# Two model blocks on one core: the down product's first tiles in another order, a head's output in two pairs, residuals ahead of sums, gated groups on exchanged PSUM banks

## The chip, the cores and the metric

One core of a Trainium2 chip runs one program. The metric is the device time of one execution in microseconds (us). The kernel before took 2742.44 us, the median of three runs (2739.47, 2742.44 and 2748.93).

## The reference

Two model blocks run one after the other on the same 256 tokens of width 2048, in fp32. The parts that the change touches are the end of the first block, and in the second block the attention to a memory and the gated product:

```python
# end of the first block
u = causal_dwconv(h @ w_up, conv_w, conv_b)        # 2 * 5632 columns
g, val = jnp.split(u, 2, axis=-1)
x = x + gate_f * ((silu(g) * val) @ w_down)        # "up" and "down"
x = rms_norm(x, final_norm_g)
...
# second block
x = x + memory_attention(h, mem_n, w_q, w_k, w_v, w_o)   # 4 heads of 512, then "xo"
h = rmsnorm(x, ln_ffn)
x = x + (silu(h @ w_gate) * (h @ w_up)) @ w_down         # "gu" and "down2"
return rmsnorm(x, final_norm)
```

## The kernel before, in words

**One stream of halves.** All weights come as a stream of 442 tiles of 128 x 2048, each used as two halves of 128 x 1024, so 884 halves. Every half h goes through the same chain: SP's queue loads the tile into one of four slots of `raw`; ScalarE rounds it to fp32r (`hi`, line 543, into one of four slots of `w_hi`, after half h - 4 was used); GpSimd computes the rest, raw minus rounded (`low_part`, line 520, `w_lo`); TensorE multiplies with both (`half_T`, lines 1207 to 1211; `half_two`, lines 1224 and 1226; `half_N`, lines 1245 to 1249) and counts `half_used`. Activations are split in the same way into `a_hi` (ScalarE) and `a_lo` (VectorE). TensorE's order of halves is the order in which the program is written, each engine works strictly in its own written order, and semaphores alone tie the engines together. H0[name] is the number of the first half of a product: "up" starts at half 186, "down" at 362, "xq" at 556, "xo" at 588, "gu" at 620, "down2" at 796.

**Groups and banks.** A group is 512 output columns, 8 halves. PSUM has eight banks. `acc(G)` is banks 0 and 1 or banks 2 and 3, by the group's parity; `acc_two(g)` is banks 0 to 3 for even g and 4 to 7 for odd g. The first matmul of a group waits on `evac[G % 2]` until the group two before it was read out.

**End of "up", start of "down".** After the last half of group 21 of "up", ScalarE copies half of the group's sums out of PSUM (`second_sums`, line 895), VectorE adds them (line 2370) and runs the convolution (lines 2061 and 2066), which frees banks 4 to 7; ScalarE's silu (line 859) waits for that convolution, and its next `hi` stands behind the silu. "down" takes 22 steps of four halves: a step is one set of four chunks of the hidden rows (`hidden_high`, line 871, on ScalarE and `hidden_low`, line 2042, on VectorE, two slots of `a_both` in turn), two halves into `acc_two(0)` and two into `acc_two(1)`.

**Cross-attention and "xo".** For each of four heads x TensorE computes scores, transposes, and the head's output (`values_x`, line 1783: four chunks into banks 6 and 7), between halves of the running product. For heads 2 and 3 ScalarE casts the output straight into `a_hi` (`xo_high`, line 1072) and VectorE forms `a_lo` (`low`, line 1949). Halves 6 and 7 of "xo" need the chunks of head 3. Half 8 x g of "xo" starts group g; VectorE's `residual` (line 2030) adds a finished group to `res` and frees its banks; `add_up` (line 1939) sums squares that ScalarE writes (`square2`, line 563) after it has scaled the residual (`ffn_gain`, line 556).

**"gu".** Groups 0 and 1 use `acc`, that is banks 0 to 3; groups from 2 on use `acc_two(g)`, so group 2 uses banks 0 to 3 too. VectorE's `gate_rows` (line 2678), ScalarE's `gate_silu` (line 1126) and VectorE's `swiglu` (line 2686) read a group out. During group 1 TensorE transposes the residual in four quads through banks 4 to 7, and ScalarE copies them (`res_turned`, line 1131, `rt_copied`).

Of the kernel before, what the change touches and what calls it, by code (L numbers as in the profile page):

```python
# [33 lines left out]
FF = 5632  # L34
# [71 lines left out]
for _name, _n in CONST:  # L106
# [7 lines left out]
SPLITS = [("mem", 4, 1), ("mix", 4, 1), ("moba", 2, 0), ("mixs", 2, 0), ("moba2", 6, 0), ("lnmix", 4, 1),  # L114
          ("qkv", 2, 1), ("na", 8, 0), ("mla", 8, 0), ("lnmem", 4, 1), ("xo", 4, 0), ("lnffn", 4, 1)]
AL0, TMP0, _a, _t = {}, {}, 0, 0
# [70 lines left out]
def block_program(nc, stream, ada, xT, memT, vecs, consts, onehot, relb, rpb_dram, fin_row, out, rel_small,  # L187
                  rel_dram, k_dram, v_dram):
    ctx = ExitStack()
    with ctx:  # L190
# [224 lines left out]
        def _(sp):  # L415
# [79 lines left out]
            for t in range(T0["gu"], T0["gu"] + 6):  # L495
                stream_tile(t)
            sp.wait_ge(o_ready, 28)
            sp.wait_ge(ada_summed, 6)
# [32 lines left out]
        def _(act):  # L531
# [330 lines left out]
            def hidden_high(name, n):  # L862

                if name == "down":
                    act.wait_ge(hid_ready, min(2 * n + 2, 22))
                elif n <= 10:
                    for G in (G0["gu"] + 2 * n, G0["gu"] + 2 * n + 1):
                        act.wait_ge(evac[G % 2], G // 2 + 1)
                act.wait_ge(half_used, H0[name] + (2 * n - 6 if n < 2 else 4 * (n - 1)))
                quad, a = n % 11, (n % 2) * 4  # L870
                act.copy(a_hi[:, a:a + 4, :], hidden[:, 4 * quad:4 * quad + 4, :]).then_inc(hs_ready, 1)  # L871
# [8 lines left out]
            def down(name, between):  # L880

                his(H0[name] + 4, 4)
                for n in range(2, 22):
                    hidden_high(name, n)
                    his(H0[name] + 4 * n, 4)
                    between(n)

            def second_sums(name, g, i=None):

                halves = H0[name] + 8 * g + 8  # L890
                act.wait_ge(half_used, halves if i is None else i * 16 + halves)
                taken = g - 1 if name == "up" else 22 + g - 3
                if taken > 0:
                    act.wait_ge(two_added, taken if i is None else i * 2 + taken)
                act.copy(low_sums(g), acc_two(g)[:, :, 1, :]).then_inc(lc_ready, 1)  # L895

# [177 lines left out]
            for x in range(4):  # L1074
                h0 = hx + 8 * x + 8
                u = 24 + x
                his(h0 + 3, 2)
                exp_x(u)
                his(h0 + 5, 1)
                if x == 2:  # L1080
                    act.wait_ge(o_evac, 2)
                    xo_high(0, qx_r[:, 0:4, :])
                his(h0 + 6, 2)
                copies_x(u)
                if x == 2:
                    xo_high(1, qx_r[:, 4:8, :])
                his(h0 + 8, 1)
                act.wait_ge(o_ready, u + 1)
                if x < 2:
                    act.copy(qx_r[:, 4 * x:4 * x + 4, :], x_out()).then_inc(o_evac, 1)  # L1090
                else:
                    xo_high(x, x_out())
                his(h0 + 9, 2)
# [101 lines left out]
        def _(pe):  # L1195
# [18 lines left out]

            def half_two(h, g, c0, first, last, chunks_ready=None):

                for k in range(2):
                    if chunks_ready is not None:
                        pe.wait_ge(fl_ready, chunks_ready + k)
                    for f in range(4):  # L1220
                        w = slice(k * 512 + f * P, k * 512 + (f + 1) * P)
                        o = acc_two(g)[:, f]

                        pe.matmul(o, w_hi[:, h % SLOTS, w], a_both[:, c0 + k], start=first and k == 0,  # L1224
                                  stop=False, skip_group_check=True)
                        mm = pe.matmul(o[:, 0, :], w_lo[:, h % SLOTS, w], a_hi[:, c0 + k, :], start=False,  # L1226
                                       stop=last and k == 1, skip_group_check=True)
                mm.then_inc(half_used, 1)

            def group_two(name, g, i=None):  # L1230
# [4 lines left out]
                for s in range(8):  # L1235
                    wait_half(h0 + s, i, 16)
                    half_two(h0 + s, g, 2 * s, s == 0, s == 7)

# [349 lines left out]
            def down(name, hs0):  # L1588

                G, base = G0[name], H0[name]  # L1590
                outs_tok = [[acc_tok(G), acc_tok(G + 1)], [ps[:, 4:6, :], ps[:, 6:8, :]]]
                sets = [G % 2, (G + 1) % 2]

                def step(half, n, i, first, last):
# [4 lines left out]
                    for s in range(4):  # L1599
                        cg, kp = s // 2, s % 2  # L1600
                        if first and kp == 0 and half == 0:
                            pe.wait_ge(evac[sets[cg]], (G + cg) // 2)
                        if first and s == 0 and half == 0 and name == "down":
# [6 lines left out]
                        else:  # L1610
                            half_N(base_n + s, outs_tok[half][cg], par * 4 + 2 * kp, first and kp == 0,
                                   last and kp == 1)

                for half in range(2):
                    n0 = 11 * half
                    step(half, n0, None, True, False)
                    with pe.Fori(0, 5) as i:
# [154 lines left out]
            def values_x(u):  # L1772
# [19 lines left out]
            for x in range(4):  # L1792
# [31 lines left out]
            for n in range(8, 16):  # L1824
# [19 lines left out]
        def _(dve):  # L1844
# [520 lines left out]

            def both_sums(g, n, i=None):

                dve.wait_ge(lc_ready, n + 1 if i is None else i * 2 + (n + 1))
                o = acc_two(g)[:, :, 0, :]
                dve.tensor_tensor(o, o, low_sums(g), ALU.add).then_inc(two_added, 1)  # L2370
# [261 lines left out]
            for x in range(4):  # L2632
# [35 lines left out]
            def gu_sums(g):  # L2668

                return acc(G0["gu"] + g) if g < 2 else acc_two(g)[:, :, 0, :]  # L2670

            def gate_rows(g, i=None):
# [3 lines left out]
                else:  # L2676
                    both_sums(g, 22 + g - 2, i)
                dve.tensor_tensor(conv[:, g % 2, 0:2, :], gu_sums(g)[:, 0:2, :], over_chunks(row_a, 2), ALU.mult)\
# [27 lines left out]
            def token_out(q, halves, signal):  # L2706

                o = acc_tok(G0["down2"] + q) if q < 2 else ps[:, 2 * q:2 * q + 2, :]
                dve.wait_ge(half_used, halves)
# [97 lines left out]
def _layout(a):  # L2807
# [14 lines left out]
        _tiles(np.concatenate([w_in[:, 5120:5632], w_in[:, 4096:5120]], axis=1)), _tiles(w_in[:, 0:3072]),  # L2822
        _tiles(a["w_out"][0][1024:]), _tiles(a["w_out"][0][:1024]), _tiles(_pairs(up[:, :FF], up[:, FF:])), _down_tiles(a["w_down"][0]),
        _tiles(w_in2), _tiles(uq), ukv, _tiles(a["w_out_2"][0][:1024]),
# [45 lines left out]
```

## Time and profile before

| | |
|---|---|
| runs, us | 2739.47, 2742.44, 2748.93 |
| the profiled execution's own time, us | 2743.27 |
| its span, us | 2741.5 |
| mean granted TensorE clock | 0.989 |
| TensorE busy, us | 2661.9 |
| GpSimd busy, us | 2199.5 |
| ScalarE busy, us | 1253.5 |
| VectorE busy, us | 1155.7 |

The program's instructions span 2741.5 us of the profiled execution's 2743.27 us. Busy time of TensorE is the union of its matmuls. A wait is idle time of an engine just before an instruction, with what ended it. The granted clock is 1.00 at 2.4 GHz and 0.50 at 1.2 GHz.

### The profile page before, as it was taken

Reading aid. Unit: us, or ns where it says so; the run is one execution under the profiler, and the core shown is the slowest. Engines: PE = TensorE matmul, PEld = TensorE weight load, DVE = VectorE, ACT = ScalarE, POOL = GpSimd, SP = SyncE. Lnnn points to the kernel's source line nnn. Section 1 sums busy time; section 2 is a strip of 40 time slices with the busy share of each in tenths; the row PEclk is TensorE's granted clock in tenths of the full one; section 3 lists DMA queues with packets and bytes.
Section 4 is the critical chain, followed back from the end, with each engine's and each line's share of the span. In section 5 each row is a group of like instructions: output and inputs, shape, how many; then the busy total and the mean of one; then the engine's idle time right before and its main releaser. Section 6 shows DMA issues by size and latency. Waiting matters only on the chain.

```text
span 2741.5 us, 43093 instructions
## 1 busy us (share of the span) xinstructions
PE 2661.9 (97%) x16754; PEld 2393.2 (87%) x16754; DVE 1155.7 (42%) x1330; ACT 1253.5 (46%) x1496; POOL 2199.5 (80%) x889
## 2 busy tenths in 40 slices
PE   8989899998999999999999999999999999999997
PEld 8879898897888888888899988999998888888886
DVE  5676757676465554423344155611221111113223
ACT  5435344545444444444554454533444444444444
POOL 7777665686898998799889755866878888889996
PEclk9999999999999999999999999999999999999999
DMA  9997876664565656455455543543455555555553
GB/s 372 406 413 283 348 295 245 233 255 152 208 253 206 257 207 225 169 186 195 164 192 185 190 149 110 214 153 139 161 184 193 185 192 190 185 193 189 196 188 121
DMA packets 101763, 587.98 MB, mean 214 GB/s; under 512 B 11240, under 2 KB 13416, under 8 KB 45200
## 3 DMA queue, kind: packets, MB, share of 16 engines
q1 hardware_dynamic: 93888, 570.60, 56.2%
q10 hardware_dynamic: 7760, 15.74, 1.7%
q8 instruction: 86, 1.41, 0.2%
q14 instruction: 29, 0.24, 0.0%
HBM read 579.98 MB, written 8.40 MB: 215 GB/s over the span
## 4 chain that ended last, share of the span: by engine, by line
POOL 42%; issue 28%; PE 28%; POOLq 1%; DVE 1%; DMA 0%; ACT 0%; DVEq 0%; SPq 0%; ACTq 0%
POOL w_lo L520 42%; PE ps L1224 11%; PE ps L1226 5%; PE ps L1245 3%; PE ps L1247 3%; PE ps L1249 3%; PE ps L1207 1%; PE ps L1211 1%; PE ps L1209 1%; POOLq L519 0%; DVE arena L1871 0%; POOLq L523 0%; DMA arena<-ada 0%; PE ps L1820 0%; DVE res L2740 0%
## 5 line engine op out<-in xcount | busy, mean ns | idle before, releaser
L520 POOL TENSOR_TENSOR w_lo<-raw,w_hi 128x1024 fp32r<-128x1024 f32 x884 | 2199.1, 2502 | 520.3 <-ACT w_hi L543 517.5
L543 ACT CAST w_hi<-raw 128x1024 fp32r<-128x1024 f32 x884 | 923.0, 1049 | 1161.7 <-PE ps L1226 597.1
L1224 PE MATMUL ps<-a_both,w_hi 128*128 128x512 f32 x3392 | 1192.8, 398 | 16.2 <-DVE a_both L2354 7.4
L1226 PE MATMUL ps<-a_both,w_lo 128*128 128x256 f32 x3392 | 951.4, 280 | 0.0
L1224 PEld LDWEIGHTS ps<-a_both,w_hi 128*128 128x128 f32 x3392 | 640.2, 189 | 170.5 <-issue 7.8
L1207 PE MATMUL ps<-a_both,w_hi 128*128 128x256 f32 x2384 | 689.3, 289 | 19.2 <-POOL w_lo L520 8.8
L1209 PE MATMUL ps<-a_both,w_hi 128*128 128x256 f32 x2384 | 678.3, 285 | 0.0
L1211 PE MATMUL ps<-a_both,w_lo 128*128 128x256 f32 x2384 | 678.2, 284 | 0.0
L1226 PEld LDWEIGHTS ps<-a_both,w_lo 128*128 128x128 f32 x3392 | 643.1, 190 | 0.0
L1207 PEld LDWEIGHTS ps<-a_both,w_hi 128*128 128x128 f32 x2384 | 460.7, 193 | 27.2 <-POOL w_lo L520 10.8
L1209 PEld LDWEIGHTS ps<-a_both,w_hi 128*128 128x128 f32 x2384 | 460.8, 193 | 0.7
L1211 PEld LDWEIGHTS ps<-a_both,w_lo 128*128 128x128 f32 x2384 | 460.5, 193 | 0.0
L2370 DVE TENSOR_TENSOR ps<-ps,work 128x1024 f32<-128x1024 f32 x42 | 51.7, 1232 | 512.9 <-ACT work L895 512.9
L1245 PE MATMUL ps<-w_hi,a_both 128*128 128x512 f32 x616 | 245.5, 399 | 3.1 <-DVE arena L1970 1.7
L2042 DVE TENSOR_TENSOR a_both<-arena,a_both 128x1024 fp32r<-128x1024 f32 x44 | 109.0, 2477 | 321.2 <-ACT a_both L871 321.2
L1247 PE MATMUL ps<-w_hi,a_both 128*128 128x512 f32 x616 | 241.7, 392 | 0.0
L1249 PE MATMUL ps<-w_lo,a_both 128*128 128x512 f32 x616 | 241.7, 392 | 0.0
L1871 DVE SCALAR_TENSOR_TENSOR ps<-arena,small,ps 128x1024 f32<-128x1024 f32 x114 | 146.8, 1287 | 74.8 <-DMA arena<-ada 68.1
L1245 PEld LDWEIGHTS ps<-w_hi,a_both 128*128 128x128 f32 x616 | 116.8, 190 | 28.8 <-DVE arena L1970 1.9
L1249 PEld LDWEIGHTS ps<-w_lo,a_both 128*128 128x128 f32 x616 | 116.6, 189 | 24.6
L1247 PEld LDWEIGHTS ps<-w_hi,a_both 128*128 128x128 f32 x616 | 116.8, 190 | 23.7
L2402 DVE SCALAR_TENSOR_TENSOR arena<-arena,small 128x1024 f32<-128x1024 f32 x32 | 80.5, 2535 | 33.5 <-DMA arena<-ada 33.1
(230 smaller groups left out, 1534.4 us busy)
## 6 DMA issues: line engine op xcount, KB each, us to landing
raw<-stream SPq DMA_DIRECT2D x440, 1024.0 KB, 4.8
arena<-ada SPq DMA_DIRECT2D x185, 512.0 KB, 6.8
work<-ada SPq DMA_DIRECT2D x7, 512.0 KB, 5.8
arena<-memT SPq DMA_DIRECT2D x4, 512.0 KB, 9.8
k_spill<-arena ACTq DMA_DIRECT2D x4, 512.0 KB, 8.6
res<-xT SPq DMA_DIRECT2D x4, 512.0 KB, 11.0
v_spill<-arena ACTq DMA_DIRECT2D x4, 512.0 KB, 7.1
rel_rows<-rel_row ACTq DMA_DIRECT2D x4, 512.0 KB
```

Of the source, the lines that this page charges most:

```text
L520: pool.tensor_tensor(w_lo[:, h % SLOTS], raw_half(h), w_hi[:, h % SLOTS].bitcast(F32), ALU.subtract).then_inc(lo_ready, 1)
L543: act.copy(w_hi[:, base % 4], raw[:, tile_slot, (base % 2) * HALF:(base % 2 + 1) * HALF]).then_inc(hi_ready, 1)
L1207: pe.matmul(o, w_hi[:, h % SLOTS, w], a_hi[:, c0 + k, :], start=first and k == 0 and f % 2 == 0, stop=False, skip_group_check=True)
L1209: pe.matmul(o, w_hi[:, h % SLOTS, w], a_lo[:, c0 + k, :], start=False, stop=False, skip_group_check=True)
L1211: mm = pe.matmul(o, w_lo[:, h % SLOTS, w], a_hi[:, c0 + k, :], start=False, stop=last and k == 1, skip_group_check=True)
L1224: pe.matmul(o, w_hi[:, h % SLOTS, w], a_both[:, c0 + k], start=first and k == 0, stop=False, skip_group_check=True)
L1226: mm = pe.matmul(o[:, 0, :], w_lo[:, h % SLOTS, w], a_hi[:, c0 + k, :], start=False, stop=last and k == 1, skip_group_check=True)
L1245: pe.matmul(out2[:, t, 0:width], a_hi[:, c0 + k, a], w_hi[:, h % SLOTS, w], start=first and k == 0, stop=False, skip_group_check=True)
L1247: pe.matmul(out2[:, t, 0:width], a_lo[:, c0 + k, a], w_hi[:, h % SLOTS, w], start=False, stop=False, skip_group_check=True)
L1249: mm = pe.matmul(out2[:, t, 0:width], a_hi[:, c0 + k, a], w_lo[:, h % SLOTS, w], start=False, stop=last and k == 1, skip_group_check=True)
L1871: ins = dve.scalar_tensor_tensor(out=a, in0=ada_slot(n), scalar=ck, in1=old, op0=ALU.mult, op1=ALU.add)
L2042: dve.tensor_tensor(a_lo[:, a:a + 4, :], hidden[:, 4 * quad:4 * quad + 4, :], a_hi[:, a:a + 4, :].bitcast(F32), ALU.subtract).then_inc(hl_ ...
```

## The change

Four edits, and what follows from them.

1. "down": the first two steps are taken together, first their four halves into banks 0 to 3, then their four into banks 4 to 7, so the wait for group 21's banks stands ahead of the fifth half instead of the third. The weight tiles are permuted on the host to match (`DOWN_ORDER`). ScalarE prepares one more half ahead of the third step's hidden rows, which now wait for six used halves instead of four.
2. The output of cross-attention head 3 is signalled, cast and split in two pairs of chunks (one bank each) instead of four chunks at once; half 7 of "xo" waits for the second pair.
3. VectorE does the residuals of "xo" groups 0 and 1 ahead of the two sums of squares, which were between them.
4. Groups of "gu" from 2 on use `acc_two(g + 1)`: group 2 in banks 4 to 7, group 3 in banks 0 to 3, and so on. TensorE's wait for group 1 ahead of group 2 is gone. In "down2" the two halves of the output exchange banks as well, so its start needs only group 20, and group 21 is waited for at the start of the second half.

```diff
-          ("qkv", 2, 1), ("na", 8, 0), ("mla", 8, 0), ("lnmem", 4, 1), ("xo", 4, 0), ("lnffn", 4, 1)]
+          ("qkv", 2, 1), ("na", 8, 0), ("mla", 8, 0), ("lnmem", 4, 1), ("xo", 5, 0), ("lnffn", 4, 1)]
...
-                act.wait_ge(half_used, H0[name] + (2 * n - 6 if n < 2 else 4 * (n - 1)))
+                late = 2 if name == "down" and n == 2 else 0
+                act.wait_ge(half_used, H0[name] + (2 * n - 6 if n < 2 else 4 * (n - 1) + late))
...
                 for n in range(2, 22):
+                    ahead = 1 if name == "down" and n == 2 else 0
+                    his(H0[name] + 4 * n, ahead)
                     hidden_high(name, n)
-                    his(H0[name] + 4 * n, 4)
+                    his(H0[name] + 4 * n + ahead, 4 - ahead)
...
-                act.copy(low_sums(g), acc_two(g)[:, :, 1, :]).then_inc(lc_ready, 1)
+                act.copy(low_sums(g), acc_two(g + (name == "gu"))[:, :, 1, :]).then_inc(lc_ready, 1)
...
+                elif x == 2:
+                    xo_high(x, x_out())
                 else:
-                    xo_high(x, x_out())
+                    act.wait_ge(half_used, hx + 32)
+                    act.copy(a_hi[:, 12:14, :], x_out()[:, 0:2, :]).then_inc(ah_ready, 1)
+                    act.wait_ge(o_ready, u + 2)
+                    act.copy(a_hi[:, 14:16, :], x_out()[:, 2:4, :]).then_inc(ah_ready, 1)
...
-                outs_tok = [[acc_tok(G), acc_tok(G + 1)], [ps[:, 4:6, :], ps[:, 6:8, :]]]
+                outs_tok = [[ps[:, 4:6, :], ps[:, 6:8, :]], [acc_tok(G), acc_tok(G + 1)]]
...
                         if first and kp == 0 and half == 0:
-                            pe.wait_ge(evac[sets[cg]], (G + cg) // 2)
+                            c = cg if name == "down" else 0
+                            pe.wait_ge(evac[sets[c]], (G + c) // 2)
+                        if first and kp == 0 and half == 1 and name == "down2":
+                            pe.wait_ge(evac[sets[1]], (G + 1) // 2)
...
+                def first_steps():
+
+                    for cg in range(2):
+                        pe.wait_ge(evac[sets[cg]], (G + cg) // 2)
+                        if cg == 0:
+                            pe.wait_ge(mod_ready, len(ADA_ORDER))
+                        for n in range(2):
+                            pe.wait_ge(hl_ready, hs0 + n + 1)
+                            for kp in range(2):
+                                h = base + 4 * cg + 2 * n + kp
+                                wait_half(h)
+                                half_two(h, cg, n * 4 + 2 * kp, n == 0 and kp == 0, False)
...
-                mm.then_inc(o_ready, 1)
+                    if c == 3 or x == 3 and c == 1:
+                        mm.then_inc(o_ready, 1)
...
                 for n in range(7 if x < 3 else 6, 8):
+                    if x == 3 and n == 7:
+                        al_quad(al_before("xo") + 5)
                     half(n0 + n)
...
-            pe.wait_ge(evac[(Gg + 1) % 2], (Gg + 1) // 2 + 1)
             pe.wait_ge(rt_copied, 4)
             for g in range(2, 4):
                 group_two("gu", g)
...
-                if x >= 2:
+                if x == 2:
                     xo_low(x, x_out())
+            for p in range(2):
+                dve.wait_ge(ah_ready, al_before("xo") + 4 + p)
+                dve.tensor_tensor(a_lo[:, 12 + 2 * p:14 + 2 * p, :], x_out()[:, 2 * p:2 * p + 2, :],
+                                  a_hi[:, 12 + 2 * p:14 + 2 * p, :].bitcast(F32), ALU.subtract).then_inc(al_ready, 1)
             ho = H0["xo"]
             for q in range(2):
                 G = G0["xo"] + q
                 residual(q, acc(G), ho + 8 * q + 8, evac[G % 2])
+            for q in range(2):
                 add_up(K0["lnffn"] + q, part(q))
...
+DOWN_ORDER = [0, 2, 1, 3] + list(range(4, 44))
```

The first place is ScalarE at the end of "up" and the start of "down" (line 543 is the cast of a weight half, line 871 or 872 that of the hidden rows, line 895 or 898 the copy of group 21's sums, line 859 its silu). Before:

```order
L543 CAST w_hi<-raw 128x1024
L871 CAST a_both<-arena 128x4x256
L543 CAST w_hi<-raw 128x1024 x2
L895 COPY work<-ps 128x1024
L859 ACTIVATE work<-work 128x512
L543 CAST w_hi<-raw 128x1024 x4
L871 CAST a_both<-arena 128x4x256
L543 CAST w_hi<-raw 128x1024 x4
```

With the change:

```order
L543 CAST w_hi<-raw 128x1024
L872 CAST a_both<-arena 128x4x256
L543 CAST w_hi<-raw 128x1024 x2
L898 COPY work<-ps 128x1024
L859 ACTIVATE work<-work 128x512
L543 CAST w_hi<-raw 128x1024 x5
L872 CAST a_both<-arena 128x4x256
L543 CAST w_hi<-raw 128x1024 x3
```

The cast of the ninth half of "down" moved ahead of the third hidden cast; the copy, the silu and the casts behind the silu stand where they stood.

The second place is VectorE from the last cross-attention head to the last residual of "xo" (line 1949 or 1982 forms a low part, line 2030 or 2063 is a residual, line 1939 or 1972 a sum of squares). Before:

```order
L1949 TENSOR_TENSOR a_both<-ps,a_both 128x4x256 [waits ah_ready]
L2030 TENSOR_TENSOR res<-ps,res 128x1024 [waits half_used]
L1939 TENSOR_REDUCE stage_v<-work 128x256 [waits sq2_ready]
L2030 TENSOR_TENSOR res<-ps,res 128x1024 [waits half_used]
L1939 TENSOR_REDUCE stage_v<-work 128x256 [waits sq2_ready]
L2030 TENSOR_TENSOR res<-ps,res 128x1024 [waits half_used]
L1949 TENSOR_TENSOR a_both<-work,a_both 128x4x256 [waits ah_ready] x3
```

With the change:

```order
L2682 TENSOR_TENSOR a_both<-ps,a_both 128x2x256 [waits ah_ready] x2
L2063 TENSOR_TENSOR res<-ps,res 128x1024 [waits half_used] x2
L1972 TENSOR_REDUCE stage_v<-work 128x256 [waits sq2_ready] x2
L2063 TENSOR_TENSOR res<-ps,res 128x1024 [waits half_used]
L1982 TENSOR_TENSOR a_both<-work,a_both 128x4x256 [waits ah_ready] x3
```

One subtraction of four chunks became two of two chunks, and the residual of group 1 moved ahead of the first sum of squares.

## Rows read from the trace of the kernel before

**Rows 1.** The page, busy time of each engine over the span.
```profile
PE 2661.9 (97%) x16754; PEld 2393.2 (87%) x16754; DVE 1155.7 (42%) x1330; ACT 1253.5 (46%) x1496; POOL 2199.5 (80%) x889
```

**Rows 2.** Waits of PE over the span: total us, times, longest.
```profile
PE ps L1207 <- DVE a_both L1949: 5.2, 2, 2.7
...
PE ps L1224 <- DVE work L2066: 3.1, 1, 3.1
...
PE ps L1224 <- DVE arena L2686: 2.2, 1, 2.2
...
PE ps L1207 <- DVE res L2030: 1.2, 1, 1.2
```

**Rows 3.** Timeline of PE, each group's first matmul behind a wait (start, duration, us).
```profile
1159.49 0.78 PE L1224 MATMUL ps<-a_both,w_hi 128*128 128x512 f32 x1 [3.10 <-DVE work L2066]
...
1904.04 3.62 PE L1783 MATMUL ps<-work,arena 128*128 128x256 f32 x16
1910.11 0.36 PE L1207 MATMUL ps<-a_both,w_hi 128*128 128x256 f32 x1 [2.45 <-DVE a_both L1949]
...
1964.86 0.39 PE L1207 MATMUL ps<-a_both,w_hi 128*128 128x256 f32 x1 [1.19 <-DVE res L2030]
...
2042.22 0.50 PE L1224 MATMUL ps<-a_both,w_hi 128*128 128x512 f32 x1 [2.24 <-DVE arena L2686]
```

**Rows 4.** Windows: length, busy us of PE, PEld, DVE, ACT, POOL, granted clock.
```profile
1159.50:1163.00 3.50, 3.50 (x11) 3.02 (x12) 0.69 (x1) 2.49 (x3) 1.88 (x1) 0.51 0.00 0
1163.00:1166.60 3.60, 3.60 (x22) 3.15 (x21) 0.00 (x0) 1.05 (x1) 3.56 (x3) 1.00 0.00 0
1910.50:1913.90 3.40, 3.40 (x18) 3.40 (x17) 0.00 (x0) 0.00 (x0) 1.60 (x1) 0.50 0.16 19
1963.60:1967.00 3.40, 2.21 (x19) 2.15 (x19) 1.20 (x2) 2.16 (x5) 0.00 (x0) 1.00 0.60 255
2043.60:2047.00 3.40, 3.40 (x12) 2.90 (x11) 0.00 (x0) 0.32 (x1) 1.24 (x1) 0.50 0.30 43
1180.00:1300.00 120.00, 120.00 (x694) 105.99 (x693) 33.88 (x27) 54.86 (x54) 110.25 (x44) 1.00 0.52 187
1920.00:1960.00 40.00, 40.00 (x335) 40.00 (x335) 0.00 (x0) 15.61 (x17) 33.32 (x15) 1.00 0.52 184
```

**Rows 5.** Timeline of DVE and ACT at the start of "down".
```profile
1156.10 3.34 DVE L2066 SCALAR_TENSOR_TENSOR work<-ps,vec,work 128x255 f32<-128x255 f32 x8
...
1159.47 0.63 ACT L859 ACTIVATE work<-work 128x512 f32<-128x512 f32 x1 [6.68 <-DVE work L2066]
1160.01 1.98 ACT L543 CAST w_hi<-raw 128x1024 fp32r<-128x1024 f32 x2
```

**Rows 6.** Timeline of POOL and DVE in the first steps of "down".
```profile
1161.12 9.57 POOL L520 TENSOR_TENSOR w_lo<-raw,w_hi 128x1024 fp32r<-128x1024 f32 x4 [6.58 <-ACT w_hi L543]
...
1181.98 5.34 POOL L520 TENSOR_TENSOR w_lo<-raw,w_hi 128x1024 fp32r<-128x1024 f32 x2 [0.36 <-ACT w_hi L543]
...
1169.02 2.75 DVE L2042 TENSOR_TENSOR a_both<-arena,a_both 128x1024 fp32r<-128x1024 f32 x1 [8.19 <-ACT a_both L871]
```

**Rows 7.** Timeline of ACT and DVE at the last cross-attention head, and one half-size VectorE operation.
```profile
1901.37 0.59 ACT L1067 COPY work<-ps 128x512 f32<-128x512 f32 x1 [2.21 <-PE ps L1768]
...
1907.70 1.01 ACT L1072 CAST a_both<-ps 128x1024 fp32r<-128x1024 f32 x1 [4.80 <-PE ps L1783]
...
1908.74 1.22 DVE L1949 TENSOR_TENSOR a_both<-ps,a_both 128x1024 fp32r<-128x1024 f32 x1 [13.64 <-ACT a_both L1072]
...
2041.47 0.69 DVE L2686 TENSOR_TENSOR arena<-ps,work 128x512 f32<-128x512 f32 x1 [0.69 <-ACT work L1126]
```

**Rows 8.** Timeline of DVE around groups 2 and 3 of "xo".
```profile
1961.64 2.03 DVE L1939 TENSOR_REDUCE stage_v<-work 128x256 f32<-128x1024 f32 x1 [42.79 <-ACT work L563]
1963.59 1.21 DVE L2030 TENSOR_TENSOR res<-ps,res 128x1024 f32<-128x1024 f32 x1
```

**Rows 9.** Timeline of ACT, the copy of the last turned residual quad in "gu".
```profile
2037.29 1.01 ACT L1131 COPY res<-ps 128x1024 f32<-128x1024 f32 x1
```

More of the change, by code:

```diff
@@ L496, in _ @@
                 stream_tile(t)
-            sp.wait_ge(o_ready, 28)
+            sp.wait_ge(o_ready, 29)
             sp.wait_ge(ada_summed, 6)
@@ L1213, in half_T, with half_two @@
                 mm.then_inc(half_used, 1)
-            def half_two(h, g, c0, first, last, chunks_ready=None):
+            def half_two(h, g, c0, first, last, chunks_ready=None, turned=0):
                 for k in range(2):
@@ L1221, in half_two @@
                         w = slice(k * 512 + f * P, k * 512 + (f + 1) * P)
-                        o = acc_two(g)[:, f]
+                        o = acc_two(g + turned)[:, f]
                         pe.matmul(o, w_hi[:, h % SLOTS, w], a_both[:, c0 + k], start=first and k == 0,
@@ L1236, in group_two @@
                     wait_half(h0 + s, i, 16)
-                    half_two(h0 + s, g, 2 * s, s == 0, s == 7)
+                    half_two(h0 + s, g, 2 * s, s == 0, s == 7, turned=int(name == "gu"))
             def half_N(h, out2, c0, first, last, width=512):
@@ L1612, in step @@
                                    last and kp == 1)
+                def first_steps():
[9 more added lines that the diff above has]
+                                half_two(h, cg, n * 4 + 2 * kp, n == 0 and kp == 0, False)
                 for half in range(2):
                     n0 = 11 * half
+                    if half == 0 and name == "down":
+                        first_steps()
+                        with pe.Fori(0, 4) as i:
+                            step(half, 2, i, False, False)
+                            step(half, 3, i, False, False)
+                        step(half, 10, None, False, False)
+                        continue
                     step(half, n0, None, True, False)
@@ L2363, in _, with both_sums @@
                     ffn_scaled(c + 2)
-            def both_sums(g, n, i=None):
+            def both_sums(g, n, i=None, turned=0):
                 dve.wait_ge(lc_ready, n + 1 if i is None else i * 2 + (n + 1))
-                o = acc_two(g)[:, :, 0, :]
+                o = acc_two(g + turned)[:, :, 0, :]
                 dve.tensor_tensor(o, o, low_sums(g), ALU.add).then_inc(two_added, 1)
@@ L2668, in gu_sums @@
             def gu_sums(g):
-                return acc(G0["gu"] + g) if g < 2 else acc_two(g)[:, :, 0, :]
+                return acc(G0["gu"] + g) if g < 2 else acc_two(g + 1)[:, :, 0, :]
             def gate_rows(g, i=None):
@@ L2676, in gate_rows @@
                 else:
-                    both_sums(g, 22 + g - 2, i)
+                    both_sums(g, 22 + g - 2, i, 1)
                 dve.tensor_tensor(conv[:, g % 2, 0:2, :], gu_sums(g)[:, 0:2, :], over_chunks(row_a, 2), ALU.mult)\
@@ L2706, in token_out @@
             def token_out(q, halves, signal):
-                o = acc_tok(G0["down2"] + q) if q < 2 else ps[:, 2 * q:2 * q + 2, :]
+                o = ps[:, 4 + 2 * q:6 + 2 * q, :] if q < 2 else acc_tok(G0["down2"] + q)
                 dve.wait_ge(half_used, halves)
@@ L2822, in _layout @@
         _tiles(np.concatenate([w_in[:, 5120:5632], w_in[:, 4096:5120]], axis=1)), _tiles(w_in[:, 0:3072]),
-        _tiles(a["w_out"][0][1024:]), _tiles(a["w_out"][0][:1024]), _tiles(_pairs(up[:, :FF], up[:, FF:])), _down_tiles(a["w_down"][0]),
+        _tiles(a["w_out"][0][1024:]), _tiles(a["w_out"][0][:1024]), _tiles(_pairs(up[:, :FF], up[:, FF:])), _down_tiles(a["w_down"][0])[DOWN_ORDER],
         _tiles(w_in2), _tiles(uq), ukv, _tiles(a["w_out_2"][0][:1024]),
```

## The prediction, made before the changed kernel ran

> **What bounds the kernel now.** I read the page first: TensorE is busy 2661.9 of 2741.5 us and GpSimd 2199.5 [rows 1]. So TensorE is the bound nearly everywhere, and what is left to win is its 80 us of idle time. Next come TensorE's waits over the span [rows 2]; four of them lie where the edits are: 3.1 us behind a convolution (line 2066), the second of the two behind a low part (line 1949), 1.2 us behind a residual (line 2030), 2.2 us behind a gated product (line 2686). The timeline gives their places [rows 3]: 1159.49 (fresh banks in the first step of "down"), 1910.11 (half 6 of "xo"), 1964.86 (group 3 of "xo"), 2042.22 (group 2 of "gu"). Together they idle 3.10 + 2.45 + 1.19 + 2.24 = 9.0 us.
>
> The windows show a second cost [rows 4]. Behind three of the four waits the granted clock is 0.50 to 0.51, the 1.2 GHz level, for some 3.4 us: 11 matmuls in the 3.5 us from 1159.5, 22 in the 3.6 us after. Behind the 1.19 us wait it stays 1.00. A stretch at half rate loses 3.4 x 0.50 = 1.7 us, so the three lose 5.1 us on top of the 9.0.
>
> Two undisturbed windows give TensorE's pace [rows 4]. In "down" 694 matmuls in 120 us are 16 to a half, so 2.77 us per half, while GpSimd makes a low half in 110.25 / 44 = 2.51 us. In "xo" 335 in 40 us at 24 to a half are 2.87 us per half. GpSimd is thus not far behind TensorE in "down", and a wait that goes there may only uncover GpSimd. That is the point to check edit by edit.
>
> **Edit 1, "down".** TensorE finished two halves of "down" 3.10 us before 1159.49, at 1156.39, and waited for the convolution that ran from 1156.10 for 3.34 us [rows 3, 5]. With the change it has four halves that need no fresh bank: two more take 2 x 2.77 = 5.5 us, to 1161.9. The banks are free at 1159.4, so this wait goes whole. What is late next is the fifth half's weights. Its cast stands on ScalarE behind the silu that waits for the same convolution: silu at 1159.47, cast at 1160.01, and GpSimd's four low halves start at 1161.12 and take 9.57 us, 2.39 each, so the first is there at 1163.5 [rows 5, 6]. None of this waits for TensorE, so it doesn't move. TensorE wanted it at 1161.9: a new wait of 1.6 us. The halves after it follow at 2.39 on GpSimd against 2.77 on TensorE, so they arrive in time. The third hidden set now waits for six halves instead of four: it is cast after the sixth, near 1169.2, takes about 1.05 on ScalarE and 2.75 on VectorE [rows 6], so it is there near 1173.1; TensorE wants it four halves after 1163.5, at 1174.6. It is hidden by 1.5 us, and if that cover were gone it would cost the difference. The weight cast put ahead of it is due earlier than it and costs nothing. The tiles' new order moves no DMA: the same transfers in the same slots. Gain: 3.10 + 1.7 - 1.6 = 3.2 us. Bounds: 1.5 if the clock falls behind the new wait too, 4.8 if the new wait is not there.
>
> Beside each VectorE subtraction of a hidden set GpSimd slows down: a pair of low halves takes 5.34 us where two of the first four took 4.79 [rows 6], so 0.55 us for a 2.75 us subtraction. In the sum the ninth half's weights, beside the third set's subtraction, are ready near 1173.7, 0.9 us ahead of TensorE. The Trainium skill ("SBUF — State Buffer", Terms) says that VectorE and GpSimd share one port pair, held for a whole instruction, and that the loser is blocked fully. By that rule this low half would take 2.39 + 2.75 and come at 1175.8, 1.2 us late, and the sum below would be 11.5 instead of 12.7; the row's 0.55 us speaks against it, and I go by the row.
>
> **Edit 2, last head.** The head's 16 matmuls start at 1904.04 and run 3.62 us, to 1907.66; then a cast of 1.01 us and a subtraction of 1.22 us, one behind the other, give the 2.45 us wait [rows 3, 7]. In two pairs: the first eight matmuls are done near 1905.9; a half-size ScalarE copy takes 0.59 and a half-size VectorE operation from PSUM 0.69 [rows 7], so the first pair's low part is there near 1907.3, just as the last values start. I leave 0.1 us of the wait. The second pair follows at 1907.7 + 0.6 + 0.7 = 1909.0, and half 7 starts one half later, at 1910.3: hidden by 1.3 us. Splitting adds about 0.2 us to each of the two engines, which are idle there. Without the wait the clock should stay up: gain 2.45 + 1.7 - 0.1 = 4.05. Bounds: 2.3 if the clock falls all the same, 4.2.
>
> **Edit 3, residuals ahead.** The residual of group 1 ran at 1963.59, right behind a sum of squares at 1961.64 that had sat 42.79 us waiting for ScalarE [rows 8]. Its group had been done eight halves, 23 us, earlier. Moved ahead, it runs there, and the 1.19 us go. The first sum then runs when it did; the second no longer waits for a late residual. ScalarE's weight casts behind the scaling of group 1 come earlier too, so nothing new is late. Gain 1.19 to 1.7 (weights that ran close behind), I take 1.3.
>
> **Edit 4, banks.** Group 2 of "gu" waited 2.24 us for group 1's read-out [rows 3]. Its new banks need the last turned quad, copied by 2037.29 + 1.01 = 2038.3 [rows 9], while TensorE arrives at 2042.22 - 2.24 = 2039.98: ready 1.7 us ahead. Group 3 needs group 1 only eight halves later. Gain 2.24 + 1.7 = 3.95, bounds 2.2 and 4.0. In "down2" the wait for group 21 was next to nothing in the matmuls; 0.2 us, between 0 and 0.4.
>
> **The sum.** 3.2 + 4.05 + 1.3 + 3.95 + 0.2 = 12.7 us. Against the profiled execution's own 2743.27 that is 2730.6; the median of the runs shown is 0.8 lower, which gives 2729.7. I predict 2730.0, 0.45% faster. About 0.3% (8.2 us) is what a measurement of this kernel can tell from no change; the shown runs lie 9.5 us apart.
>
> **The rivals.**
> *The clock falls behind the new wait too.* For it: waits of 2.2 to 3.1 us were followed by 0.50 [rows 3, 4]. Against: 1.19 us was not, and 1.6 is nearer to that. It costs 1.7 us: gain 11.0, 2731.4.
> *The clock falls anyway.* If its falls belong to the stretch and not to the wait, all 5.1 us stay lost: gain 12.7 - 5.1 = 7.6, 2735.0, within what counts as no change. For it: I have no run without these waits. Against: the stretch without a long wait stayed at 1.00 [rows 4].
> *One edit doesn't do what it says.* Another semaphore may hold the same matmul; the dearest place is group 2 of "gu", where the last quad's copy would have to be 1.7 us later than its row. Gain 12.7 - 3.95 = 8.8, 2733.8.
> *Slower: GpSimd takes over in "down".* The stall gave GpSimd time to run ahead; without it, TensorE reaches each half just as it is made. If GpSimd then needs more than 2.77 us per half, TensorE goes at its pace for 84 halves; above 2.77 + 12.7 / 84 = 2.92 us per half the whole is slower than before; at 3.07, 84 x 0.30 - 12.7 = 12.5 us slower, 2755. For it: the lead is nearly gone at the fifth half. Against: 2.51 us with the subtractions included [rows 4]; the lead should come back by a quarter of a microsecond per half.
>
> **How the numbers follow.** As forecast 0.66, clock behind the new wait 0.12, clock anyway 0.12, one edit without effect 0.07, slower 0.03. The forecast's terms by their bounds give gains of 9 to 15 us; with the runs' own spread of a few us on either side and the rivals up to 2735, I take 2723 to 2738, which leaves out the slower case and the outermost runs. Faster by over 0.3%: most of the first two and the fourth, half of the third, 0.79; within 0.3% 0.18; slower 0.03.
>
> **What would show it.** In the changed profile TensorE's waits behind lines of the convolution at "down", the low part at "xo", the residual and the gated product should be gone, and a new wait for a low half of weights of about 1.6 us should stand at the fifth half of "down". The mean granted clock should rise from 0.989 by some 0.002, with no window at 0.50 at the three places. Later halves of "down" should wait for nothing until the places where they did. I am wrong if the new wait is over 3 us, if a window at 0.50 stays where no wait is, or if GpSimd ends waits throughout "down".

## The result and the profile after

The kernel after takes 2732.62 us, the median of 15 runs (2728.61 to 2738.33); the kernel before, timed beside it, 2742.44 us (15 runs, 2730.64 to 2751.07). The ratio is 0.9966, with a 95% interval from 0.9952 to 0.998: 9.8 us faster. The profiled execution took 2729.01 us (span 2727.2, mean clock 0.991).

The page of the kernel after, busy time of each engine; it answers to [rows 1]:

```profile
PE 2659.3 (98%) x16754; PEld 2393.0 (88%) x16754; DVE 1159.6 (43%) x1331; ACT 1254.3 (46%) x1497; POOL 2200.6 (81%) x889
```

TensorE's waits of the kernel after between 1100 and 2100 us (total us, times, longest), where [rows 2] had the four:

```profile
PE ps L1232 <- POOL w_lo L520: 4.0, 5, 1.6
PE ps L1253 <- DVE arena L2003: 1.7, 1, 1.7
PE ps L1501 <- DVE a_both L2049: 1.2, 1, 1.2
PE ps L1215 <- DVE arena L2003: 1.0, 2, 0.9
PE ps L1215 <- POOL w_lo L520: 1.0, 4, 0.3
PE ps L1483 <- DVE arena L2556: 1.0, 1, 1.0
```

No wait for the convolution, the low part, the residual or the gated product is left. What is new is the 1.6 us in the first row, for a low half of weights. The timeline of TensorE in the kernel after shows it at the fifth half of "down" (the first row below), and no wait at the first matmul of half 6 of "xo", of its group 3 and of group 2 of "gu" (answers to [rows 3]):

```profile
1152.24 0.47 PE L1232 MATMUL ps<-a_both,w_hi 128*128 128x512 f32 x1 [1.58 <-POOL w_lo L520]
...
1895.11 0.35 PE L1215 MATMUL ps<-a_both,w_hi 128*128 128x256 f32 x1
...
1947.01 0.28 PE L1215 MATMUL ps<-a_both,w_hi 128*128 128x256 f32 x1
...
2021.51 0.40 PE L1232 MATMUL ps<-a_both,w_hi 128*128 128x512 f32 x1
```

Windows of the kernel after at three of these places, columns as in [rows 4]:

```profile
1152.20:1155.70 3.50, 3.46 (x19) 3.05 (x20) 0.00 (x0) 0.59 (x2) 3.45 (x2) 1.00 0.14 19
1895.00:1898.40 3.40, 3.40 (x29) 3.33 (x28) 0.69 (x1) 1.63 (x3) 1.42 (x1) 1.00 0.00 0
...
2021.50:2024.90 3.40, 3.40 (x21) 2.97 (x20) 1.38 (x2) 1.88 (x3) 0.79 (x2) 1.00 0.13 53
```

The granted clock is 1.00 (2.4 GHz) where it was 0.50 to 0.51, behind the new wait too, and 19 matmuls run where 11 did.

So far this is what was forecast. But "up", where the change touches nothing, also moved. Windows of TensorE alone in "up", "down" and "gu" (length, busy us, matmuls, granted clock, DMA share, GB/s), first of the kernel before:

```profile
700.00:1100.00 400.00, 400.00 (x2266) 1.00 0.60 224
...
1200.00:1320.00 120.00, 120.00 (x695) 1.00 0.53 192
...
2110.00:2430.00 320.00, 320.00 (x1848) 1.00 0.53 190
```

and of the kernel after:

```profile
700.00:1100.00 400.00, 400.00 (x2309) 1.00 0.61 229
...
1200.00:1320.00 120.00, 118.88 (x673) 1.00 0.49 177
...
2110.00:2430.00 320.00, 320.00 (x1814) 1.00 0.51 186
```

At 16 matmuls to a half, "up" went from 400 / (2266 / 16) = 2.82 to 2.77 us per half, "gu" the other way, from 2.77 to 2.82, and "down" from 2.76 to 118.88 / (673 / 16) = 2.83. (By its count of matmuls a window gives either pace to 0.01 us only: 2.76 and 2.77 are one pace, 2.82 and 2.83 the other.) In "up" and "gu" TensorE is busy all the time at full clock, so the difference comes neither from waits nor from the clock. The timeline shows the two paces directly. Kernel before, "gu", two starts eight pairs of matmuls apart (one of 512 columns and one of 256 to a pair):

```profile
2199.91 0.39 PE L1224 MATMUL ps<-a_both,w_hi 128*128 128x512 f32 x1
...
2202.69 0.39 PE L1224 MATMUL ps<-a_both,w_hi 128*128 128x512 f32 x1
```

Kernel after, the same:

```profile
2199.94 0.40 PE L1232 MATMUL ps<-a_both,w_hi 128*128 128x512 f32 x1
...
2202.77 0.40 PE L1232 MATMUL ps<-a_both,w_hi 128*128 128x512 f32 x1
```

Eight pairs take 2.78 us in the one and 2.83 in the other. "up" has 176 halves, "down" 88 and "gu" 160 at their pace (groups 2 to 21), so at 0.05 us per half going from one to the other moves some 9, 4 and 8 us.

How much earlier the same half starts in the kernel after gives the balance of the 14.2 us between the profiled executions:

| stretch | gain, us |
|---|---|
| everything ahead of "up" (unchanged code) | 2.4 |
| "up" (unchanged code) | 9.0 |
| start of "down", edit 1 | 3.0 |
| rest of "down" | -2.7 |
| from there to the last head | 0.7 |
| last head, edit 2 | 4.2 |
| residuals of "xo", edit 3 | 1.8 |
| start of group 2 of "gu", edit 4 | 4.0 |
| rest of "gu" | -8.4 |
| "down2" and end | 0.4 |

The four places give 13.0 us; most of the rest is the pace. What the experiments had to settle is whether the pace is chance or a consequence of the change, and what the edits are worth without it.

### The profile page after: what moved, and what is told of

It reads as the page before. It is cut to its first block, busy times and chain, and to the rows that moved or that the text cites. A ratio compares the mean times of both kernels' runs of the same rounds, so it can differ in the third digit from the quotient of the medians.

```text
span 2727.2 us, 43087 instructions
## 1 busy us (share of the span) xinstructions
PE 2659.3 (98%) x16754; PEld 2393.0 (88%) x16754; DVE 1159.6 (43%) x1331; ACT 1254.3 (46%) x1497; POOL 2200.6 (81%) x889
## 4 chain that ended last, share of the span: by engine, by line
POOL 38%; PE 36%; issue 25%; POOLq 1%; DVE 0%; DMA 0%; ACT 0%; DVEq 0%; SPq 0%; ACTq 0%
POOL w_lo L520 38%; PE ps L1232 11%; PE ps L1234 6%; PE ps L1253 3%; PE ps L1255 3%; PE ps L1257 3%; PE ps L1215 3%; PE ps L1219 3%; PE ps L1217 3%; PE ps L1814 1%; PE ps L1789 1%; POOLq L519 0%; DVE arena L1904 0%; DMA arena<-ada 0%; POOLq L523 0%
```

## The experiments

All kernels compute the whole of the reference. Unless said otherwise the base is the kernel after. The two repeats, edit 4 alone and the casts alone ran beside one run of the kernel before at 2733.39 us; two and two, four and four and the wait put back beside one at 2741.12.

**The kernel before, once more** (no edit).

> The kernel before, profiled once more. The two profiles differ in TensorE's pace in the products of paired matmuls (512 and 256 columns): before took 2.83 us per half in up, 2.77 in down and 2.77 in gu; after took 2.77, 2.83 and 2.83. Theory 1 (the pace is drawn anew in every execution, at each pause of TensorE): the four waits are the same again within 0.2 us, and at least one of the three products has the other pace than in the first profile, with a time that differs by 5 to 10 us per changed product. Rival (the pace belongs to the program's text): 2.83, 2.77, 2.77 again, and a time within 2 us of the first profile.

It took 2734.75 us. TensorE's waits between 1100 and 2100 us, four of the rows:

```profile
PE ps L1224 <- DVE work L2066: 3.1, 1, 3.1
PE ps L1207 <- DVE a_both L1949: 2.5, 1, 2.5
...
PE ps L1224 <- DVE arena L2686: 2.2, 1, 2.2
...
PE ps L1207 <- DVE res L2030: 1.2, 1, 1.2
```

Its windows of TensorE in "up", "down" and "gu":

```profile
700.00:1100.00 400.00, 400.00 (x2310) 1.00 0.61 228
...
1200.00:1320.00 120.00, 118.91 (x673) 1.00 0.48 175
...
2110.00:2430.00 320.00, 320.00 (x1849) 1.00 0.52 188
```

The same program, the same four waits, but now 2.77 in "up" and 2.83 in "down". So in these two products the pace can differ between two executions of one program, and the difference is no effect of the change. The clock differs as well: behind the 2.45 us wait, whose matmul started at 1903.17, it stayed at 1.00 this time.

```profile
1903.00:1906.40 3.40, 3.23 (x27) 3.27 (x28) 0.02 (x1) 0.03 (x1) 2.17 (x1) 1.00 0.13 19
```

**The kernel after, once more** (no edit).

> The changed kernel, profiled once more. Theory 1 (drawn anew at pauses): up may take either pace; gu, which is now entered without a pause, may take either too. Theory 2 (entered without a pause, gu always runs at 2.83): gu at 2.83 again, 160 halves by 0.055 us = 8.8 us longer than at 2.77, so that the wait that edit 4 removes is paid back. The four waits stay gone, the new wait at the fifth half of down is 1.6 us again.

2735.87 us; no stretch at half clock between 653.6 and 2725.5 us, and the new wait is 1.59 us. "up" was at 2.82 (x2266 in the 400 us), "down" at 2.77, and "gu" again at 2.82:

```profile
2110.00:2430.00 320.00, 320.00 (x1814) 1.00 0.52 184
```

"up" and "down" changed sides, "gu" did not.

The pace can also change inside a product, at a short wait and with no fall of the clock. In the first profile of the kernel after "down" goes at 2.82 to 2.83 up to 1310 us. There TensorE waits 0.82 and 0.30 us, and from 1347 us on 1.03 and 0.27. Between these waits eight pairs take 2.77 us, behind them 2.83 (two starts eight pairs apart each; the clock stays at 1.00 from 1300 to 1400 us):

```profile
1326.74 0.39 PE L1232 MATMUL ps<-a_both,w_hi 128*128 128x512 f32 x1
...
1329.51 0.39 PE L1232 MATMUL ps<-a_both,w_hi 128*128 128x512 f32 x1
...
1359.69 0.40 PE L1232 MATMUL ps<-a_both,w_hi 128*128 128x512 f32 x1
...
1362.52 0.40 PE L1232 MATMUL ps<-a_both,w_hi 128*128 128x512 f32 x1
```

**Edit 4 alone on the kernel before**, with its exchange in "down2"; its two main places:

```diff
-                        o = acc_two(g)[:, f]
+                        o = acc_two(g + turned)[:, f]
...
-            pe.wait_ge(evac[(Gg + 1) % 2], (Gg + 1) // 2 + 1)
```

> The kernel before with edit 4 alone. By the prediction: the wait of 2.24 us ahead of group 2 of gu and the stretch at half clock behind it are gone, 3.9 to 4.0 us at that place; the waits of 3.1, 2.45 and 1.19 us stay, with half clock behind the first two. Theory 2 expects gu at 2.83 us per half from group 2 on, theory 1 either pace.

2747.19 us. The 2.24 us wait is gone, the other three stand (3.2, 2.5 and 1.2). "gu" is at 2.82:

```profile
2110.00:2430.00 320.00, 320.00 (x1813) 1.00 0.52 184
```

Against the kernel before, half for half, it gains 4.0 us at the start of group 2 of "gu" and loses 8.3 us from there to the end of "gu". In these two profiles edit 4 alone thus costs more than it saves, and the whole loss is the pace.

**The wait ahead of group 2 of "gu" put back**, the banks still exchanged.

```diff
                 half_of("T", "gu", n)
+            pe.wait_ge(evac[(Gg + 1) % 2], (Gg + 1) // 2 + 1)
             pe.wait_ge(rt_copied, 4)
```

> The changed kernel with the wait for group 1 put back ahead of group 2 of gu, the banks still exchanged. The wait of 2.2 us and the half clock behind it return, 4.0 us lost at that place. Theory 2: TensorE starts anew there, so gu may run at 2.77, as in both profiles of the kernel before, and then gains 8.8 us over the rest of gu, a net gain of 4.8. If it runs at 2.83 the wait costs 4.0 us and gives nothing back; that would leave open whether the start decides.

2732.71 us. The wait is back (2.24 us, for the gated product) and so is the half clock behind it, with 13 matmuls in 3.4 us, and the pace is 2.77 again; windows of all engines and of TensorE alone:

```profile
2032.90:2036.30 3.40, 3.40 (x13) 2.81 (x12) 0.00 (x0) 0.00 (x0) 1.69 (x1) 0.50 0.08 19
...
2110.00:2430.00 320.00, 320.00 (x1848) 1.00 0.53 190
```

Against the kernel after, half for half, the wait cost 4.0 us and the pace returned 8.3: here the wait that edit 4 takes out more than pays for itself. Entered without the pause "gu" was at 2.82 in four executions of four (two of the kernel after, edit 4 alone, and the next experiment), with it at 2.77 in three of three (two of the kernel before, and this one). Whether at this place the pause or the half clock behind it decides, these runs don't separate; in "down" above a pause without a fall of the clock was enough to change the pace. Seven executions are also few: the unprofiled runs, taken up below, leave room for a "gu" at 2.83 behind the wait.

**The casts of the fifth and sixth halves of "down" ahead of the silu** on ScalarE, to take away the new wait.

```diff
             second_sums("up", 21)
+            his(H0["down"] + 4, 2)
             ffn_silu(1, G0["up"] + 21)
...
-                his(H0[name] + 4, 4)
+                early = 2 if name == "down" else 0
+                his(H0[name] + 4 + early, 4 - early)
```

> The changed kernel with the casts of the fifth and sixth halves of down ahead of group 21's silu on ScalarE. If the 1.6 us wait that is left at the fifth half of down is due to the cast standing behind the silu, it goes, since both casts have their slots free before the silu's convolution ends, and nothing else comes late: 1.6 us less at that place. Rival: the silu comes later by two casts (2 us) and holds up the third hidden set, or GpSimd is late anyway; then a wait of 1 us or more stands at the fifth or ninth half.

2732.69 us. Between 1130 and 1320 us TensorE waits for this and no more:

```profile
PE ps L1234 <- POOL w_lo L520: 1.1, 2, 0.8
```

Both come after 1305 us, in the stretch where the other kernels wait too. The 1.58 us are gone and nothing else came late at the start of "down": GpSimd held TensorE only because its input stood behind the silu. Half for half, the start of "down" gained 1.8 us on the kernel after. The time doesn't show it: this execution was 4.3 us behind that one before "up" began, and lost 1.7 us in a stretch at half clock at 1629.0. That stretch came 7 us behind a 1.7 us wait, which every other profiled execution has too, without such a stretch.

**One pace: two matmuls of 512 columns, then two of 256**, in all three products.

```diff
-                    for f in range(4):
...
+                    for f0 in range(0, 4, 2):
+                        for low in (False, True):
+                            for f in range(f0, f0 + 2):
```

> The changed kernel with the matmuls of a half in up, down and gu in another order: two of 512 columns, then two of 256 columns, instead of one and one. The sums are the same. Theory 2 says that the two paces (2.77 and 2.83 us per half) are two regular patterns of the alternation of 512 and 256 columns that TensorE falls into when it starts; with another order there should be one pace, 2.77 or near it, in all three products, and gu takes 160 by 0.055 = 8.8 us less than in the four profiles that entered it without a pause. Rival: the pace has to do with the weights' arrival or with PSUM's banks; then 2.83 stays in gu.

2723.15 us. The same sums, another order. All three products go at 2.79:

```profile
700.00:1100.00 400.00, 400.00 (x2299) 1.00 0.61 228
...
2110.00:2430.00 320.00, 320.00 (x1838) 1.00 0.52 188
```

**Four and four** (`range(0, 4, 4)` and `f0 + 4` in the same loops).

> The same with four matmuls of 512 columns, then four of 256. Theory 2: one pace, at most 2.77 us per half, in all three products. By the paces of products whose matmuls are all of one width (2.72 us for 12 of 512 columns, 2.88 us for 24 of 256), 8 of each should take 8 x (0.2267 + 0.120) = 2.77 us. Rival: 2.83 stays.

2729.19 us, 2.80 in all three products (x2283 in the 400 us, x1826 in the 320). I had expected 2.77: a longer run of equal widths is not faster. But it has one pace as well.

**The pairs' order in the first half of each group only**, with the casts first.

```diff
-                    half_two(h0 + s, g, 2 * s, s == 0, s == 7, turned=int(name == "gu"))
+                    half_two(h0 + s, g, 2 * s, s == 0, s == 7, turned=int(name == "gu"), pairs=s == 0)
```

> The changed kernel with both earlier edits that helped in a smaller dose: the order two of 512, two of 256 columns only in the first half of each group of up and gu and of each step of down, one and one in the other halves; and the casts of the fifth and sixth halves of down ahead of the silu. If the pace is set by how TensorE enters the alternation, the first half sets it once per group for all three products alike: 2.77 everywhere (the rest of a group) would be the best time of all, some 3 to 5 us under e5; 2.83 everywhere would be the worst. Rival (the pace once taken survives a half in another order): a mixture of both paces as in the kernel before.

2721.45 us in a single run: "up" at 2.77, "down" at 2.82, "gu" 2.82 in group 2 and 2.77 from then on. So the pace changes within a product here too, but this order does not force the faster one, and the time is that of the best version below.

**The pairs' order on the kernel before and on the kernel after**, side by side on one chip: what the four edits are worth when all executions have one pace.

> The kernel before, with the products of up, down and gu in the order two of 512 columns, then two of 256 (one pace in all runs so far, 2.79 us per half), and none of the four edits. Theory (the edits save about 13.3 us at their places, and the paces of the one-by-one order blur this to the 9.8 us between the medians): the four waits of 3.1, 2.45, 1.2 and 2.2 us stand again, the pace is 2.79 in all three products, and the time is 12 to 14 us above that of the kernel after with the same order, less 1.7 for each of the three waits behind which the clock does not fall this time; near 2736. Rival (the edits are worth only the difference of the medians, and something other than the pace gives the rest back): 9 to 10 us above, whatever the clock did.

> The kernel after with the order two of 512 columns, then two of 256, the partner of the run of the kernel before with that order, in five rounds. Theory: pace 2.79 in all three products, waits as in the kernel after, near 2723, and a spread of its executions of under 8 us where the kernel before has some 20, since the three products, 424 halves of two paces 0.06 us apart, are worth 23 us. Rival (the spread comes from the clock or the transfers at the start): a spread like that of the kernel before.

The kernel before with this order: 2734.37 us (7 runs, 2732.88 to 2736.66), 0.9956 [0.9941, 0.9971] of the kernel before. The kernel after with it: 2722.96 us (6 runs, 2722.3 to 2726.68), 0.9917 [0.99, 0.9935]. The kernel before itself had 2747.53 (12 runs, 2739.36 to 2752.37). Of the first, the windows behind three of its four waits, which all stand again, at half clock as in [rows 4], and "up" and "gu" by TensorE alone:

```profile
1150.00:1153.40 3.40, 3.01 (x9) 2.62 (x10) 1.02 (x2) 2.51 (x3) 1.39 (x1) 0.52 0.00 0
1900.80:1904.20 3.40, 3.40 (x19) 3.40 (x18) 0.00 (x0) 0.00 (x0) 1.66 (x1) 0.50 0.10 14
2033.90:2037.30 3.40, 3.40 (x13) 2.92 (x12) 0.00 (x0) 0.24 (x1) 1.30 (x1) 0.50 0.30 39
...
700.00:1100.00 400.00, 400.00 (x2300) 1.00 0.61 228
...
2110.00:2430.00 320.00, 320.00 (x1840) 1.00 0.53 187
```

and of the second:

```profile
700.00:1100.00 400.00, 400.00 (x2298) 1.00 0.61 228
...
2110.00:2430.00 320.00, 320.00 (x1839) 1.00 0.53 188
```

Half for half, the second of the two profiled executions gains 2.75 us at the start of "down" (new wait 1.8), 4.16 at the last head, 1.81 at the residuals, 4.06 at "gu" and 0.32 in "down2": 13.1 us, and outside these places less than 0.2 us from the start of "up" to the end. The profiled executions differ by 12.8 us, the medians by 11.4. That is 0.6 less than the least that I had expected and 1.6 above the 9.8 of the one-by-one order; the theory's terms hold at the places, and why the medians lie 1.7 us closer than the places I leave open. A half-clock stretch that some executions lack, as in the first experiment, is worth that much; but of the unprofiled runs only the mean clock is known, to 0.001, and one such stretch moves that by 3.4 x 0.5 / 2735 = 0.0006. The spread is settled: 3.8 and 4.4 us between the extremes, against 13.0 us for the kernel before beside them.

**The best version: pairs' order and casts first** on the kernel after.

> The changed kernel with the order two of 512, two of 256 columns in all halves of up, down and gu, and with the casts of the fifth and sixth halves of down ahead of the silu. By e5 all three products run at 2.79 in every execution, and the 1.76 us wait at the fifth half goes as in e4: about 2721 to 2724 us in every run, a spread of a few us (where the kernel before has 20), 0.7 to 0.8% under the kernel before. Rival: the pace varies between executions here too; then the runs spread over 10 us or more.

2721.34 us (6 runs, 2719.83 to 2726.57), 0.9921 [0.9895, 0.9948] of the kernel before beside it (2743.02). The new wait is gone, the pace 2.79 (x2299, x1839). Its slowest run is below the fastest of the kernel after (2728.61), though the two were not run side by side. Half for half it gains 2.0 us on the kernel after with pairs, all of it at the fifth half of "down": that is the price of the new wait at equal pace.

## Why the prediction came out as it did

The time forecast was 2730.0 us, from 2723 to 2738; the median is 2732.62. By its own steps:

- **Edit 1**: forecast 3.2 us with a new wait of 1.6, at the fifth half, behind a low half of weights. Measured 3.0 and 1.58; at equal pace 2.75 with a wait of 1.8. The cause was confirmed by moving the casts.
- **The third hidden set and the shared time of VectorE and GpSimd**: forecast ready 1.5 us ahead, and the ninth half's weights 0.9 us ahead. The timeline of the kernel after, VectorE, GpSimd and the ninth half's first matmul, and last GpSimd in the kernel before, beside the 2.75 us subtraction of [rows 6]:

```profile
1159.30 3.39 DVE L2075 TENSOR_TENSOR a_both<-arena,a_both 128x1024 fp32r<-128x1024 f32 x1 [9.87 <-ACT a_both L872]
...
1159.20 2.42 POOL L520 TENSOR_TENSOR w_lo<-raw,w_hi 128x1024 fp32r<-128x1024 f32 x1
...
1161.57 3.39 POOL L520 TENSOR_TENSOR w_lo<-raw,w_hi 128x1024 fp32r<-128x1024 f32 x1
...
1163.62 0.40 PE L1232 MATMUL ps<-a_both,w_hi 128*128 128x512 f32 x1
...
1168.27 2.42 POOL L520 TENSOR_TENSOR w_lo<-raw,w_hi 128x1024 fp32r<-128x1024 f32 x1
```

  The set is there at 1159.30 + 3.39 = 1162.69, 0.9 us ahead; the ninth half's weights, which GpSimd began at 1159.20, at 1161.62, 2.0 us ahead. Neither is late, but the prediction read [rows 6] wrongly: it took 2.75 us for the subtraction's own length and 0.55 us for all that the two engines cost each other. Most of the 2.75 us is waiting. In the kernel before, the half that GpSimd was then making ends at 1168.27 + 2.42 = 1170.69, and the subtraction at 1169.02 + 2.75 = 1171.77, some 1.1 us later. In the kernel after, the half ends at 1161.62 and the subtraction at 1162.69, again some 1.1 us later. Of the 44 such subtractions in this execution 42 start while GpSimd makes a half; they take 1.36 to 3.39 us, and every one ends 1.08 to 1.09 us after that half. The two that start with GpSimd idle take 1.23 us. The other way round, the half that GpSimd begins at 1161.57, while the subtraction is under way, takes 3.39 us where a half by itself takes 2.4, and ends 2.3 us after the subtraction, as do all 42 that begin in this way.

  So each engine's instruction waits until the other's is done, and of the two the one that started first goes on at its usual speed: here the ninth half, by 0.1 us. The Trainium skill ("SBUF — State Buffer", Terms) says that the two engines share one port pair, held for a full instruction, with the loser fully blocked. The trace agrees; what was wrong is the prediction's use of that rule, in which GpSimd lost and waited 2.75 us, so that the ninth half came 1.2 us late.
- **Edit 2**: forecast 4.05, measured 4.17, and no wait is left where I had kept 0.1.
- **Edit 3**: forecast 1.3, between 1.19 and 1.7; measured 1.81, beyond the upper bound. This term was too small: I priced the visible wait and took only 0.1 for what follows it. Half for half 1.46 us fall at the wait and 0.36 us a few halves behind it.
- **Edit 4**: forecast 3.95, measured 4.0 at its place. But a step of the prediction failed here: **"Two undisturbed windows give TensorE's pace"**. A pace read from one execution was taken as a constant. It has two values, 2.77 and 2.83 us per half, and "gu" went at the slower one in all four profiles without the wait. Behind the 4.0 us saved stood 8.3 us lost, which no term, bound or rival had.
- **"down2"**: forecast 0.2, measured 0.3 at equal pace.
- **The clock**: forecast up by some 0.002, measured from 0.989 to 0.991. The rivals (it falls behind the new wait too, it falls anyway) are both out. In six profiled executions with the new wait, of 1.58 to 1.81 us, no stretch at half clock followed it, and at the three places none came in any profile in which the wait there was gone.
- **GpSimd as the bound of "down"**: out. The lead grew from 0.15 us at the fifth half to 2.0 at the ninth, and the later waits in "down" are 2.4 us in four pieces, against 2.6 in four before.

The sum, 12.7, stands against 13.1 us at the places at equal pace. It is not what the medians show: 9.8 us. The saving at the places was real, and part of it was paid back by the pace of "gu". How large that part is over many runs stays open. With 8.3 us paid back in every run, and "up" and "down" at like paces in both kernels, 13.1 - 8.3 = 4.8 us would be left, and the medians show 5.0 more. One reason may be how often "up" and "down" had the faster pace in either set of runs, another that "gu" is not always at 2.77 in the kernel before. My estimate for that kernel with "up" and "down" both at the slower pace and "gu" at the faster is 2743.27 + 88 x 0.05 = 2747.7 us, and 6 of its 15 runs took longer, up to 2751.07. The stretch ahead of "up" can be a part of that, as it ended anywhere from 635.5 to 640.5 us in the thirteen profiles. None of these long runs was profiled, so neither reason is shown.

That the median came within 3 us of the forecast, and inside the range, is thus in part luck: the terms at the places were nearly right, but a pace that the prediction did not know moves a single run by more than the whole gain.

## What to carry to other kernels

When a product runs without a wait at full clock, compare its pace between two executions of the same program before taking it as a constant: here 2% of pace over 424 halves outweighs any single wait. A wait taken out is to be priced at its place and then followed to the end of the stage behind it, half for half, since the way TensorE starts into the stage can decide the stage's pace. A duration in a profile can hold waiting: before it is priced, the same instruction is to be looked up where the other engine is idle (here 1.23 us against 2.75). Where a median moves by less than the spread of the runs, remove the source of the spread (here, an order of matmuls that has only one pace) and measure the edits on that base.

## What the runs showed of the hardware

- A stream of matmuls of 512 and 256 columns in turn has two regular paces at the same granted clock of 1.00: 2.77 and 2.83 us per 16 (0.347 and 0.353 per pair). Two and two gives 2.79 and four and four 2.80, in every product looked at. The pace can change at a wait of 0.3 to 1.0 us without a fall of the clock. What sets it physically I can't say.
- Waits of TensorE of 3.1 to 3.2 us were followed by some 3.4 us or more at half clock in four of four profiled executions (before twice, edit 4 alone, before with pairs), the 2.24 us one in four of four (before twice, wait put back, before with pairs), the 2.45 us one in three of four, the 1.6 to 1.8 us one at "down" in none of six. A 1.7 us wait near 1620 us, which all thirteen profiled executions have, was followed by one in a single execution, 7 us behind its end and 2.4 us behind a further wait of 0.95 us. The length of a wait alone does not decide it.
- VectorE's subtraction of a hidden set and GpSimd's low half of weights don't run at the same time in the kernel after: the one that starts second ends as if it had begun when the first was done. In 42 of 42 cases VectorE ended 1.08 to 1.09 us after GpSimd's half (1.23 us with GpSimd idle), and in 42 of 42 GpSimd 2.3 us after VectorE (2.4 us by itself).
